# Delta rule: the second tile's output moved into the next pair's steps

**Profile.** One profiled execution on the slowest core, in us unless ns is written; L12 is line 12 of the kernel. 1 busy time (PEld: TensorE's weight loads), 2 busy tenths in 40 slices (PEclk: granted clock), 3 DMA queues, 4 the chain that ended last, 5 costly groups with the idle time before them and its releaser, 6 DMA issues.

```text
span 4207.5 us, 54716 instructions
## 1 busy us (share of the span) xinstructions
PE 3971.7 (94%) x21264; PEld 2219.8 (53%) x21264; DVE 2239.4 (53%) x4580; ACT 1084.4 (26%) x2250; POOL 66.9 (2%) x124
## 2 busy tenths in 40 slices
PE   6999997898999999999999999978899999999997
PEld 3545554567555555555554455545675545554553
DVE  3256666546455444554543566675463654445446
ACT  2246553344210000000022565534341100000001
POOL 0000000000000000000000000000000000000000
PEclk9999998899999999999999999989999999999998
DMA  6233111233322231120132121112223111111111
GB/s 225 75 127 140 48 54 38 99 109 126 105 76 91 91 121 61 41 83 33 43 119 80 53 75 48 59 63 99 104 98 112 51 41 41 32 40 58 68 35 60
DMA packets 128066, 327.94 MB, mean 78 GB/s; under 512 B 10816, under 2 KB 61696, under 8 KB 121280
## 3 DMA queue, kind: packets, MB, share of 16 engines
q1 hardware_dynamic: 107968, 268.79, 18.4%
q0 software_dynamic: 9792, 35.86, 2.2%
q10 hardware_dynamic: 10048, 19.80, 1.6%
HBM read 261.42 MB, written 54.47 MB: 75 GB/s over the span
## 4 chain that ended last, share of the span: by engine, by line
PE 78%; DVE 12%; DVEq 3%; ACT 3%; issue 2%; ACTq 1%; DMA 1%; SPq 0%
PE PS L1401 36%; PE PS L865 11%; PE PS L1145 5%; PE PS L1424 4%; DVE big L2037 3%; DVE big L2040 2%; PE PS L850 2%; DVE big L2216 2%; PE PS L974 2%; PE PS L1312 2%; PE PS L1494 1%; DVE hT L2040 1%; PE PS L799 1%; PE PS L903 1%; PE PS L1332 1%
## 5 line engine op out<-in xcount | busy, mean ns | idle before, releaser
L865 PE MATMUL PS<-hT,ring 128*128 128x512 f32 (+1 forms) x2304 | 840.8, 509 | 2.8 <-ACTq L1720 2.8
L865 PEld LDWEIGHTS PS<-hT,ring 128*128 128x128 f32 x2304 | 370.9, 195 | 322.4 <-issue 306.1
L1401 PE MATMUL PS<-hT,ring 128*128 128x512 f32 x832 | 367.8, 593 | 6.7 <-issue 6.7
L1401 PE MATMUL PS<-xT 128*128 128x512 f32 x704 | 309.9, 592 | 3.5 <-DVEq L2783 2.7
L1401 PE MATMUL PS<-hT,xT 128*128 128x512 f32 x704 | 310.8, 594 | 0.0
L1401 PEld LDWEIGHTS PS<-hT,ring 128*128 128x128 f32 x832 | 156.9, 190 | 207.6 <-issue 207.3
L1754 ACT ACTIVATE big<-xT,tk 128x896 bf16<-128x896 f32 (+2 forms) x192 | 232.1, 1209 | 55.3 <-DVEq L2233 43.8
L2216 DVE TENSOR_SCALAR_CACHE_REDUCE big<-xT,tk 128x384 bf16<-128x384 f32 (+5 forms) x262 | 215.2, 821 | 26.0 <-issue 0.5
L1145 PE MATMUL PS<-big,ring 128*128 128x512 f32 x512 | 227.0, 592 | 0.0
L1401 PEld LDWEIGHTS PS<-xT 128*128 128x128 f32 x704 | 133.5, 190 | 172.9 <-issue 167.8
L1565 ACT ACTIVATE big<-big 128x1152 f32<-128x1152 f32 x72 | 83.9, 1165 | 543.7 <-DVEq L2966 529.6
(11 more groups left out here) (391 smaller groups left out, 5311.0 us busy)
## 6 DMA issues: line engine op xcount, KB each, us to landing
big<-in_w_ada SPq DMA_DIRECT2D x80, 512.0 KB, 6.1
ring<-in_w_in SPq DMA_DIRECT2D x54, 512.0 KB, 3.6
scr<-big POOLq DMA_DIRECT2D x40, 576.0 KB, 3.3
ring<-in_w_gate SPq DMA_DIRECT2D x44, 512.0 KB, 3.6
ring<-in_w_up SPq DMA_DIRECT2D x44, 512.0 KB, 4.5
ring<-in_w_out SPq DMA_DIRECT2D x32, 512.0 KB, 3.6
hT<-in_kcache SPq DMA_DIRECT2D x16, 1024.0 KB, 6.6
hT<-in_vcache SPq DMA_DIRECT2D x16, 1024.0 KB, 6.9
```

Source lines behind the costliest of these rows:

```text
L865: x = mm(PS[:, o:o + m], w[:, k, :], hT[:, k, c0:c0 + m], start=(k == 0), stop=(k == KT - 1))
L1401: i = mm(bank(b), w[:, k, :], x[:, k, :], start=(k == 0), stop=(k == n - 1))
```

**Starting point.**

| what | before |
| --- | --- |
| median of three runs | 4203.19 us |
| the profiled execution's own time | 4209.69 us |
| its span | 4207.5 us |
| TensorE busy | 3971.7 us (94%) |
| VectorE busy | 2239.4 us (53%) |
| ScalarE busy | 1084.4 us (26%) |

**Reference program.**

```python
S, o = lax.scan(_gdn_chunk, S0, (q, k, v, g, beta))      # 64-token chunks, in order
o = o * lax.rsqrt(jnp.mean(o * o, axis=-1, keepdims=True) + EPS) * norm_g
o = o * jax.nn.silu(gate.reshape(B, T, GDN_HEADS, GDN_DV))
```

**Change tried.** The second tile's `out_scale`, `turn_out` and `gate_out` of pairs 0 to 2 move from the pair's end and the next pair's start to hops inside the next pair (ScalarE after the copy of keys and values, TensorE after level 1, VectorE at level 2). The squares of the new pair wait for `r` of the old pair's last chunk. The first tile's turn and gating move from chunk 0 to chunk 1 of the second tile. The turns write two PSUM banks that they did not use before (columns 3072 and 3584), and the scaling's scratch is a bank of PSUM in place of `am`. Gate rows are loaded four hops into the middle of the pair, after `out` of the tile that frees their buffer. The last prompt pair and the samples keep the old order.

```diff
@@ SyncE
+                        if 1 <= q <= 3:
+                            sp.wait_ge(*g["out"].at(l, 2 * q))
+                            for p, t in enumerate(PAIRS[q + 1]):
+                                load_gate(q - 1, t, p)
...
-                        if q < 3:
-                            sp.wait_ge(*g["out"].at(l, 2 * q + 2))
-                            for p, t in enumerate(PAIRS[q + 2]):
-                                load_gate(q, t, p)
@@ TensorE
                         i.then_inc(*g["row"].up())
-                        if q:
-                            turn_out(PAIRS[q - 1][1])
+                        if sample:
+                            turn_out(7, 768)
                         yield
                         pe.wait_ge(*g["sq"].at(l, q + 1))
-                        if q:
-                            pe.wait_ge(*g["out"].at(l, 2 * q))
+                        if sample:
+                            pe.wait_ge(*g["out"].at(l, 8))
...
                             i.then_inc(*g["w"].up())
+                            if v == 1 and 1 <= q <= 3:
+                                turn_out(2 * q - 1, 3584)
                             yield
...
                                 i.then_inc(*g["ks"].up())
+                                if p == 1 and c == 1 and q < 3:
+                                    turn_out(pair[0], 3072)
                                 yield
...
-                                if p == 1 and c == 0:
-                                    turn_out(pair[0])
+                                if p == 1 and c == 0 and q == 3:
+                                    turn_out(pair[0], 768)
@@ ScalarE
+                        if 1 <= q <= 3:
+                            sc.wait_ge(*g["r"].at(l, 4 * q))
                         for p in range(np_):
                             sc.wait_ge(*gq_in[p].at(l, q + 1))
                             i = act_(d["sqb"][...], glq[p][...], ACT.Square)
...
                         act_(d["kvn"]..., PS[:, 0:n], ACT.Copy).then_inc(*g["kvn"].up())
                         yield
+                        if 1 <= q <= 3:
+                            out_scale(2 * q - 1, gbuf[0], bank(6, 256).rearrange("p (h v) -> p h v", h=4))
                         yield
...
-                                if c == 1:
-                                    out_scale(t)
+                                if c == 1 and (p == 0 or q == 3):
+                                    out_scale(t, d, d["am"])
@@ VectorE
-                        if q:
+                        def second_out(b0):
                             dv.wait_ge(*g["ot"].at(l, 2 * q))
                             dv.wait_ge(*gg_in[(q - 1) % 2][1].at(l, (q - 1) // 2 + 1))
-                            gate_out(2 * q - 1, glg[(q - 1) % 2][1], 768)
+                            gate_out(2 * q - 1, glg[(q - 1) % 2][1], b0)
...
+                        if sample:
+                            second_out(768)
                         yield
...
                         for v in range(1, last + 1):
                             lv += 1
+                            if v == 2 and 1 <= q <= 3:
+                                second_out(3584)
                             yield
```

More of the change, by code:

```diff
@@ L689, in gdn_sp @@
                                 load_q(t, p)
-                        for i in range(23 if q < 4 else 12):
+                        for i in range(4):
                             yield
-                        if q < 3:
-                            sp.wait_ge(*g["out"].at(l, 2 * q + 2))
-                            for p, t in enumerate(PAIRS[q + 2]):
-                                load_gate(q, t, p)
+                        if 1 <= q <= 3:
+                            sp.wait_ge(*g["out"].at(l, 2 * q))
+                            for p, t in enumerate(PAIRS[q + 1]):
+                                load_gate(q - 1, t, p)
+                        for i in range(19 if q < 4 else 8):
+                            yield
                         if q == 3:
@@ L976, in _, with turn_out @@
                     i.then_inc(*vn_done.up())
-                def turn_out(t):
+                def turn_out(t, o):
                     pe.wait_ge(*g["on"].at(l, t + 1))
@@ L981, in turn_out @@
                     for hp in range(2):
-                        i = nc.tensor.transpose(PS[:, 768 + hp * 128:896 + hp * 128], ot[:, hp * 128:(hp + 1) * 128], ident)
+                        i = nc.tensor.transpose(PS[:, o + hp * 128:o + 128 + hp * 128], ot[:, hp * 128:(hp + 1) * 128], ident)
                     i.then_inc(*g["ot"].up())
@@ L1768, in gdn_act, with out_scale @@
                     lv = 0
+                    def out_scale(t, d, scratch):
+                        sc.wait_ge(*g["oe"].at(l, t + 1))
+                        for h in range(4):
+                            act_(scratch[:, h, :], d["ot"][:, h, :], ACT.Square, accum_out=gst[:, h:h + 1])
+                        dr()
+                        exp_table()
+                        act_(gst[:, 4:8], gst[:, 0:4], ACT.Ln, scale=1.0 / 64, bias=eps_t[:, :])
+                        dr()
+                        act_(gst[:, 0:4], gst[:, 4:8], ACT.Exp, scale=-0.5)
+                        dr()
+                        for h in range(4):
+                            act_(d["ot"][:, h, :], d["ot"][:, h, :], ACT.Copy, scale=gst[:, h:h + 1])
+                        dr().then_inc(*g["on"].up())
                     for q, pair in enumerate(PAIRS):
@@ L1799, in gdn_act @@
                             yield
[L1801 to L1813, removed]
                         if sample:
@@ L1817, in gdn_act @@
                                 yield
-                            out_scale(8)
+                            out_scale(8, d, d["am"])
                             yield
@@ L2405, in quad, with first_out @@
                             return x.rearrange("p (a h) c -> p a h c", h=4)
-                        if q:
+                        def second_out(b0):
                             dv.wait_ge(*g["ot"].at(l, 2 * q))
                             dv.wait_ge(*gg_in[(q - 1) % 2][1].at(l, (q - 1) // 2 + 1))
-                            gate_out(2 * q - 1, glg[(q - 1) % 2][1], 768)
+                            gate_out(2 * q - 1, glg[(q - 1) % 2][1], b0)
+                        def first_out(b0):
+                            dv.wait_ge(*g["ot"].at(l, 2 * q + 1))
+                            dv.wait_ge(*gg_in[q % 2][0].at(l, q // 2 + 1))
+                            gate_out(2 * q, glg[q % 2][0], b0)
+                        if sample:
+                            second_out(768)
                         yield
@@ L2480, in gdn_dve @@
                                     b3(ga[r, t, G_BETA:G_BETA + 4], 64), ALU.mult).then_inc(*g["vn"].up())
+                                if p == 1 and c == 1 and q < 3:
+                                    first_out(3072)
                                 yield
[L2482 to L2485, removed]
+                                if p == 1 and c == 0 and q == 3:
+                                    first_out(768)
                                 dv.wait_ge(*g["su"].at(l, ch))
```

**Effect.** Change in run time: -0.55%.

The changed kernel takes 4180.67 us (median of 4 runs, 4176.41 to 4185.97), the kernel before 4203.39 us beside it (4 runs, 4201.57 to 4205.64). The ratio is 0.9945, with a 95% interval of 0.993 to 0.996: 22.7 us, where about 11 were forecast.

What follows compares the result with a forecast made beforehand. The prediction took TensorE's program order and its few waits as the bound. Waits on scaling, ScalarE's chain and waits for squares gave 15.9 us; less 5 us, about 11 remained: 4192 us, between 4181 and 4203.

Steps and rivals of the forecast that it cites:

- the sum: At pair starts in both layers: removed waits and ScalarE chain total 15.9 us, less 5 us coming back, leaving about 11.
- TensorE's waits for the scaling at the early turns: At the early turns, TensorE's waits on ScalarE's scaling go: 4.7 us in layer 0 and 4.5 in layer 1.
- ScalarE's chain at the third transitions: At the fourth pair's start, scaling leaves ScalarE's chain ahead of the squares: some 2.85 us a layer, 5.7 in two.
- waits for the squares: At the pair's start, TensorE's wait for the new pair's squares goes: 0.5 us a layer.
- what would come back: Inside the new pair, a longer wait for normalised keys and a possible fresh table load return 5 us.
- The direction and the place: Faster, by removing TensorE's waits at the pair's start; chance 0.63 of a gain over 0.2%.
- fresh table load: On ScalarE, the moved scaling can meet another table load of 1.28 us; counted within the 5 us coming back.
- the first tile's early turns: In the pair's early steps, turning the first tile two steps later spares TensorE a wait there too.
- The slower rival: At six transitions, moved scaling and a table load delay level copies: 25 us against 16 saved, about 4212 us; slower 0.06.

**Why the gain was twice the forecast.**

**The cause.** ScalarE's scaling of the old pair's last output stood in front of two things that the next pair needs: the turn (TensorE's transposition of that output), for which TensorE waited (12.3 us in all, 10.0 of them at the second tiles), and, in ScalarE's own order, the squares of the new pair's queries and keys, whose sums TensorE makes next. The change takes the scaling out of both roads at once. With the scaling alone put back at the pair's end, the turn still moved, the kernel took 4205.29 us beside 4205.19, and TensorE's wait reappeared at the sums of squares, 13.0 us of it; with the kernel before and only the squares put ahead of the scaling it took 4201.91 us beside 4205.1 and TensorE still waited 11.7 us at the turn. With both roads closed by the change it takes 4180.67 us beside 4203.39.

**The step that failed is the sum.** It added 9.2 us of TensorE's waits for the scaling at the early turns, 5.7 us of ScalarE's chain at the third transitions (the starts of the fourth pair, one in each layer) and 1.0 us of waits for the squares, 15.9 in all, and took 5 us off for what would come back; 11 us remained, and 22.7 were measured. The 5 us did not come back, the third transitions measured 9.1 us in place of 5.7, and TensorE's clock had no term. How the 6.8 us beyond 15.9 divide stays open.

**The direction and the place were right.** The forecast was faster, through TensorE's waits at the pair's start. The list of waits after has no wait left at the turns that the change moved.

**The third transition was mis-sized, as far as the runs resolve it.** The prediction gave it the length of the scaling, 2.85 us a layer, 5.7 in all. With the third transitions alone as in the change the kernel was 9.1 us faster (4 to 12, so 5.7 is not excluded). The chain before showed more, and I did not add it: behind the scaling, on ScalarE, stand a table load of 1.28 us, SiLU of 1.17, the squares of 1.04 and a load back of 1.28 before the next step of the pair. With the scaling gone the squares run before the old output ends, and the load of the exponential's table with them. From the sums of squares to the turns of the keys the stretch fell from 7.91 to 5.77 us in both layers. The squares are not ScalarE's only road there: with the squares put ahead and the scaling left in place, the root of the sums still stood behind the scaling, and TensorE waited 3.28 us at the keys' turns in layer 0, where it had waited 4.31.

**The 5 us taken off were not given back.** The prediction feared that TensorE, arriving earlier, would wait longer for the normalised keys. That wait fell, 18.3 to 14.0 us. What stands behind it (root on ScalarE, scaling of the keys on VectorE) starts from the sums of squares, so it moves with them. At the first two transitions the way from the sums of squares to the keys' turns takes 5.77 us after, and 5.77 to 6.62 before.

No fresh table load came either. The loads of the exponential's table, before and after (instruction xcount, shortest, median and longest ns):

```profile
L1560 ACT ACT_TABLE_LOAD  x17: 1283/1283/1283, 3.4 to 3876.1; - x17
```

```profile
L1566 ACT ACT_TABLE_LOAD  x17: 1283/1283/1283, 3.6 to 3848.4; - x17
```

There are 17 in both. The Trainium skill, page "ScalarE: Activation LUTs", section "What ACT_TABLE_LOAD costs", states about 1283 ns for the load, and the trace agrees to the nanosecond. The same section of the Trainium skill adds a drain of about 1380 ns for each switch; at the load that starts at 705.85 in the kernel before, SiLU starts at 707.14, 0.01 us after the load's end, so no row behind that load shows the drain.

**Waits were added that paid nothing that shows.** The sum took the first tile's early turns at their length. With that tile moved alone the waits fell by 2.3 us and the kernel took 4205.0 us beside 4205.19 (from 5 us faster to 2 slower, too wide to tell 2.3 us from nothing); with the second tile moved alone the whole gain was there (4182.45 beside 4205.19). In the traces TensorE is some 0.8 us ahead after a first tile's turn has been taken away, and gives 0.2 to 0.6 us of it back a few hops later, where the turn now stands.

**A term was missing: the clock.** Behind the first transition of layer 1, 61 unchanged instructions kept TensorE busy for 10.30 us at a mean granted clock of 0.67 before, and for 6.91 us at 1.00 after (1.00 is 2.4 GHz, 0.5 is 1.2). Over the six transitions the stretch from the keys' turns to the end of the chunk products, which the change does not touch, was 7.9 us shorter in this pair of traces: 3.2 at the first and 4.7 at the third transitions. Over whole executions the mean granted clock rose from 0.9760 (27 executions of the kernel before) to 0.9778 (four of the kernel after); as an estimate from these and the spans, some 8 us less was withheld, which is time gained only where TensorE set the pace. No run isolates it. The kernel with only the second tile moved had low-clock stretches again in layer 1 of its trace (20.83 us to the end of the chunk products at the first transition, against 17.57) and took the same time within its interval. With products filling TensorE's wait for the scaling at the first transition the clock stayed at 1.00 up to the keys' turns, where its mean had been 0.89, but the fill ran some 2 us too long and the kernel took 4205.8 us. What share of the 22.7 us is clock stays open.

**The slower rival did not come.** The moved scaling was feared to delay the level copies that TensorE waits for. That wait is 1.4 us in total in both kernels.

**What to carry to other kernels.**

When a step holds an engine, list every road from it to that engine, in the semaphores and in the order of the engine that does the step: here two roads ran side by side, and closing either alone gained nothing that could be measured. Size the removal by the whole chain that stands behind the step in its engine's order, not by the step's own length or by the wait that the list names, since the list names only the road that ended last; here the step's length gave 5.7 us at the third transitions and the run 9.1 (4 to 12). A wait downstream whose chain starts from the moved point moved with it here, and needed no deduction.

**What the runs showed of the hardware.**

- A product of 128x512 in f32 on TensorE is not the 0.43 us of one row's instruction but two of them: five took 4.49 us as ten instructions, where 2.1 us were expected.
- Keeping TensorE busy through its wait for the scaling (2.7 us in layer 1, first transition) kept the granted clock at 1.00 over the 15.25 us up to the keys' turns, where its mean had been 0.89. Behind the next wait, 2.2 us for the keys, the mean was 0.66 over 10.04 us all the same.
- The low clock is not the same from one execution to the next: in the four executions of the kernel after its mean was 0.977 to 0.979. Nor is it at one place: with only the third transitions changed, layer 0's chunk products behind it took 1.92 us in the trace, in the whole change 1.05.
